# Key scores and window-cache copies moved to other stages, and the stick stage's sums taken in two parts

**Profiler page.** One profiled execution on the slowest core, in us unless ns is written; L12 is line 12 of the kernel. 1 busy time (PEld: TensorE's weight loads), 2 busy tenths in 40 slices (PEclk: granted clock), 3 DMA queues, 4 the chain that ended last, 5 costly groups with the idle time before them and its releaser, 6 DMA issues. The chain is left out here.

```text
span 2568.9 us, 35831 instructions
## 1 busy us (share of the span) xinstructions
PE 2226.1 (87%) x13110; PEld 1733.2 (67%) x13110; DVE 999.5 (39%) x1700; ACT 684.6 (27%) x1156; POOL 819.2 (32%) x770
## 2 busy tenths in 40 slices
PE   7999988295489787999899692799999999999994
PEld 6778766275233345888745460789889889889884
DVE  3000587455799963111012441233333333333331
ACT  6221221054244443111011100133233233233331
POOL 2130332000255541111000046345455445454542
PEclk9999999577599998999999796899999999999997
DMA  6746533422677775110132222799999999999996
GB/s 204 242 157 228 189 119 109 154 74 91 208 221 238 239 225 164 33 32 18 55 134 91 73 65 70 283 321 327 318 324 325 318 322 329 317 323 322 323 320 174
DMA packets 180975, 519.03 MB, mean 202 GB/s; under 512 B 22509, under 2 KB 78270, under 8 KB 154438
## 3 DMA queue, kind: packets, MB, share of 16 engines
q1 hardware_dynamic: 137678, 415.45, 47.1%
q0 software_dynamic: 33984, 86.60, 13.5%
q10 hardware_dynamic: 9216, 15.73, 1.8%
HBM read 441.79 MB, written 124.13 MB: 220 GB/s over the span
## 5 line engine op out<-in xcount | busy, mean ns | idle before, releaser
L2108 PE MATMUL pG_e<-xT,w_e 128*128 128x160 f32 x4224 | 627.5, 302 | 2.2 <-issue 1.3
L2108 PEld LDWEIGHTS pG_e<-xT,w_e 128*128 128x128 f32 x4224 | 586.8, 197 | 29.4 <-issue 27.6
L2208 DVE TENSOR_TENSOR w_e_lo<-w_e,w_e_hi 128x2048 fp32r<-128x2048 f32 x66 | 151.4, 2293 | 336.1 <-ACT w_e_hi L2155 336.1
L498 PE MATMUL pP<-wring,hT_hi 128*128 128x512 f32 (+2 forms) x576 | 225.7, 392 | 5.6 <-POOL wring L301 4.6
L500 PE MATMUL pP<-wring,hT_lo 128*128 128x512 f32 (+2 forms) x576 | 220.2, 382 | 0.0
L499 PE MATMUL pP<-wring,hT_hi 128*128 128x512 f32 (+2 forms) x576 | 220.0, 382 | 0.0
L2057 POOL DMA_INDIRECT x_scratch<-y_e,target x66 | 106.7, 1616 | 341.9 <-ACT y_tail L2175 341.9
L2155 ACT ACTIVATE w_e_hi<-w_e 128x2048 fp32r<-128x2048 f32 x66 | 126.1, 1911 | 328.4 <-DMA w_e<-in_w_e_down 328.4
L2198 DVE COPY xT<-pX 128x512 f32<-128x512 f32 x132 | 90.8, 688 | 233.1 <-PE pX L2092 233.1
L301 POOL TENSOR_TENSOR wring<-turned,wring 128x512 fp32r<-128x512 f32 (+1 forms) x64 | 84.1, 1354 | 211.0 <-ACT wring L335 211.0
L1395 PE MATMUL pG<-hg_hi,wg_hi 128*128 128x344 f32 x384 | 130.3, 339 | 15.2 <-DVE hg_lo L1447 15.2
(11 more groups left out here) (269 smaller groups left out, 3719.9 us busy)
## 6 DMA issues: line engine op xcount, KB each, us to landing
w_e<-in_w_e_gate SPq DMA_DIRECT2D x66, 1024.0 KB, 8.0
w_e<-in_w_e_up SPq DMA_DIRECT2D x66, 1024.0 KB, 12.9
w_e<-in_w_e_down SPq DMA_DIRECT2D x66, 1024.0 KB, 6.9
turned<-in_cache_sb_kv SPq DMA_DIRECT2D x128, 256.0 KB, 3.0
vbuf<-in_cache_sb_kv SPq DMA_DIRECT2D x128, 256.0 KB, 3.0
out<-in_cache_win_kv SPq DMA_DIRECT2D x8, 4094.0 KB, 18.6
turned<-in_w_in ACTq DMA_DIRECT2D x56, 256.0 KB, 5.2
turned<-in_w_in SPq DMA_DIRECT2D x16, 512.0 KB, 4.1
```

The lines of the kernel that those rows point to most:

```text
L498: pe.matmul(pP[:m, i % 4, :w], hi, w_hi(u), start=(c == 0), stop=False)
L2108: last = pe.matmul(pG[:, k, f * BLK:(f + 1) * BLK], wv[:, c, f, :], xT[:, r, c, :], start=(c == 0), stop=(c == KC - 1))
L2208: dve.tensor_tensor(wlo[:, r, :], w[:, r, 2, :], whi[:, r, :].bitcast(F32), ALU.subtract).then_inc(wlo_ready, 1)
```

**Old kernel.**

| what | value |
|---|---|
| median of 3 runs | 2565.33 us (2563.4 to 2576.54) |
| the profiled execution's own time | 2571.16 us |
| its span in the profile | 2568.9 us |
| TensorE busy in the span | 2226.1 us (87%) |
| VectorE busy | 999.5 us (39%) |
| ScalarE busy | 684.6 us (27%) |
| GpSimd busy | 819.2 us (32%) |
| DMA, mean over the span | 202 GB/s |
| mean granted clock of TensorE | 0.927 |

**Computes.**

```python
def project_inputs(h, pos, w_in, qn_g, kn_g):
    sq, sk, sv, dq, dk, dv, ga, gb = jnp.split(h @ w_in, offs, axis=-1)
    dq = rope(rmsnorm(dq.reshape(B, S, n_dil, HEAD_DIM), qn_g), pos).reshape(grp)
    dk = rope(rmsnorm(dk.reshape(B, S, n_dil, HEAD_DIM), kn_g), pos).reshape(grp)
    ...

def stick_breaking(q, k, v, q_pos, k_pos, bias):
    z = jnp.einsum('bqhd,bkhd->bhqk', q, k) * HEAD_DIM ** -0.5
    z = z + bias[None, :, None, None]
    causal = (k_pos[None, :] < q_pos[:, None])[None, None]
    log_stay = jnp.where(causal, jax.nn.log_sigmoid(-z), 0.0)
    between = lax.cumsum(log_stay, axis=3, reverse=True) - log_stay
    a = jnp.where(causal, jnp.exp(jax.nn.log_sigmoid(z) + between), 0.0)
    return jnp.einsum('bhqk,bkhd->bqhd', a, v)

def stick_breaking_sample(q, k, v, bias, pool, page_table):
    past = pool[page_table].reshape(DB, past_len, 2, H, D)
    ...
    kv = jnp.concatenate([past, new], axis=1)
    o = stick_breaking(q, kv[:, :, 0], kv[:, :, 1], past_len + jnp.arange(T), jnp.arange(past_len + T), bias)
    return o, new

def dilated_step(q, k_new, v_new, buf, window, dil):
    kv = jnp.concatenate([buf, jnp.stack([k_new, v_new], axis=2)], axis=1)
    ...
    return o, lse.transpose(0, 2, 1), kv[:, kv.shape[1] - keep:]
```

**Modification.** Three things move. The scores of the cached keys (load, product with the query, reduction over each head) go from the stick stage to the projection, into its items 10 to 41; their 1,024 columns are stored to DRAM and read back in the stick stage. The copies of the window caches go from the projection's sync queue to ScalarE's queue in the gate stage, one sample after every second item. The stick stage's ring of value pages has 3 slots instead of 4. In the stick stage's sums, each float32 matmul with ntri or nones becomes two fp32r matmuls, on a high and a low part of its moving data: ScalarE makes the high part of soft, VectorE its low part and both parts of later.

```diff
+    NPC = NPAGES // GP
+    NKB = 2
+    NCH = NS * NPC
+    C0 = NT + 1
...
+        kbuf = turned[:, 8:12, :].rearrange("p (n b) (j d) -> p n (b j) d", n=NKB, d=SBW)
+        prod = turned[:, 12:14, :].rearrange("p b (j d) -> p (b j) d", d=SBW)
+        q = turned[:, 14, :].rearrange("p (n d) -> p n d", n=2)
+        s_z = turned[:, 15, :].rearrange("p (s a h) -> p s a h", s=NS, h=SBH)
...
-                def move_windows(s):
-                    for g in range(NG):
-                        src = caches[g][0, s].rearrange("w a h d -> (w a h d)")[2 * GW:]
-                        dst = win_s[g][0, s].rearrange("w a h d -> (w a h d)")[:(WIN[g] - 1) * 2 * GW]
-                        sp.dma_start(dst.rearrange("(p n) -> p n", p=P), src.rearrange("(p n) -> p n", p=P)).then_inc(copies_out, 16)
+                def load_keys(n):
+                    s, c = divmod(n, NPC)
+                    if n >= NKB:
+                        sp.wait_ge(s_prod_ready, n - NKB + 1)
+                    if c == 0:
+                        sp.dma_start(q[:, s % 2, :], sc["samp"][s:s + 1, 0:SBW].broadcast_to([P, SBW])).then_inc(q_in[s % 2], 16)
+                    for j in range(GP):
+                        pg = sp.value_load(pages[0:1, n * GP + j:n * GP + j + 1], min_val=0, max_val=n_pool - 1)
+                        sp.dma_start(kbuf[:, n % NKB, j, :], pool_kv[bass.ds(pg, 1), :, 0, :].rearrange("n p d -> (n p) d")).then_inc(k_in[n % NKB], 16)
...
-                    if t == 3:
-                        move_windows(i // NT)
+                    if i == NT - 1:
+                        sp.wait_ge(stored[i % NSTAGE], store_value[i])
+                        for u in range(2):
+                            sp.wait_ge(ht_out[u], 16 * len(range(u, NT, 2)))
+                        sp.wait_ge(pages_in, 16)
+                    if 0 <= i - (C0 - 1) < NCH:
+                        load_keys(i - (C0 - 1))
+                    if i == C0 + NCH + 1:
+                        sp.wait_ge(s_score_ready, NCH)
+                        sp.dma_start(sc["sz"], turned[:, 15, :]).then_inc(sz_out, 16)
...
                         act.wait_ge(turn_psum, n_turned[j + 1])
+                        if n == 3 and t == 0:
+                            act.wait_ge(s_score_ready, NCH)
+                        if n == 4 and t == 0:
+                            act.wait_ge(sz_out, 16)
                         act.activation(turned[:, TURN_BASE[n]:TURN_BASE[n] + 4, t * P:(t + 1) * P],
...
+                def score_keys(n):
+                    s, c = divmod(n, NPC)
+                    if c == 0:
+                        dve.wait_ge(q_in[s % 2], 16 * (s // 2 + 1))
+                    dve.wait_ge(k_in[n % NKB], 16 * GP * (n // NKB + 1))
+                    if n:
+                        dve.wait_ge(s_score_ready, n)
+                    dve.tensor_tensor(prod, kbuf[:, n % NKB], q[:, s % 2, :].unsqueeze(1).broadcast_to([P, GP, SBW]),
+                                      ALU.mult).then_inc(s_prod_ready, 1)
+                    dve.wait_ge(s_prod_ready, n + 1)
+                    dve.tensor_reduce(s_z[:, s, c * GP:(c + 1) * GP, :].rearrange("p a h -> p (a h)"),
+                                      prod.rearrange("p a (h d) -> p (a h) d", d=HD), AX_X, ALU.add).then_inc(s_score_ready, 1)
...
+                    if 0 <= i - C0 < NCH:
+                        score_keys(i - C0)
...
-    NKB, NVB = 4, 4
-    V_LAG = 7
+    NVB = 3
     L = 5
-    PRODUCT = [0, 1, 2, 3]
-    SCORE = [1, 2, 3, 4]
-    LOW, LN, SOFT, SUMS, LOGIT, PROB = L, L + 1, L + 2, L + 3, L + 4, L + 5
-    VALUES = [L + 5, L + 6, L + 7, L + 8]
+    LOW, LN, SOFT, SUMS, LOGIT, PROB = 1, 2, 3, 4, 5, 6
+    VALUES = [6, 7, 8, 9]
     FOLD, GATHER = VALUES[-1] + 1, VALUES[-1] + 2
...
+        soft_hi = sb("soft_hi", [P, R, 2, QC], F32R)
+        soft_lo = sb("soft_lo", [P, R, 2, QC], F32R)
+        later_hi = sb("later_hi", [P, 2, 2, QC], F32R)
+        later_lo = sb("later_lo", [P, 2, 2, QC], F32R)
+        ntri_r = sb("ntri_r", [P, P], F32R)
+        nones_r = sb("nones_r", [P, P], F32R)
+        VW = NVB * GP * SBW
+        vbuf = spare[:, :VW].rearrange("p (n j d) -> p n j d", n=NVB, j=GP)
+        v = spare[:, VW:VW + S // P * SBW].rearrange("p (t d) -> p t d", d=SBW)
...
+                sp.dma_start(s_z[:, :, :, :].rearrange("p s a h -> p (s a h)"), sc["sz"]).then_inc(z_in, 16)
...
+                for m in range(NS * NPC):
+                    if m >= NVB:
+                        sp.wait_ge(s_v_used, m - NVB + 1)
+                    for j in range(GP):
+                        pg = sp.value_load(pages[0:1, m * GP + j:m * GP + j + 1], min_val=0, max_val=n_pool - 1)
+                        sp.dma_start(vbuf[:, m % NVB, j, :], pool_kv[bass.ds(pg, 1), :, 1, :].rearrange("n p d -> (n p) d")).then_inc(vs_in[m % NVB], 16)
...
                         if j >= R:
-                            dve.wait_ge(sums_ready, j - R + 1)
                             dve.wait_ge(later_ready, j - R + 1)
...
-                    for c in range(NPC):
-                        s = at(i, SCORE[c])
-                        if s is not None:
-                            n = s * NPC + c
-                            dve.wait_ge(s_prod_ready, n + 1)
-                            if s >= 2:
-                                dve.wait_ge(s_logit_ready, s - 1)
-                            dve.tensor_reduce(s_z[:, s % 2, c * GP:(c + 1) * GP, :].rearrange("p a h -> p (a h)"),
-                                              prod[:, :, :].rearrange("p a (h d) -> p (a h) d", d=HD), AX_X, ALU.add).then_inc(s_score_ready, 1)
...
-                    for c in range(NPC):
-                        s = at(i, PRODUCT[c])
-                        if s is not None:
-                            n = s * NPC + c
-                            if c == 0:
-                                dve.wait_ge(q_in[s % 2], 16 * (s // 2 + 1))
-                            dve.wait_ge(k_in[n % NKB], 16 * GP * (n // NKB + 1))
-                            if n:
-                                dve.wait_ge(s_score_ready, n)
-                            dve.tensor_tensor(prod[:, :, :], kbuf[:, n % NKB], q[:, s % 2, :].unsqueeze(1).broadcast_to([P, GP, SBW]),
-                                              ALU.mult).then_inc(s_prod_ready, 1)
+                    j = i - 1
+                    if 0 <= j < NI:
+                        it = items[j]
+                        off = it["off"]
+                        dve.wait_ge(soft_hi_ready, j + 1)
+                        if j >= R:
+                            dve.wait_ge(sums_ready, j - R + 1)
+                        dve.tensor_tensor(soft_lo[:, j % R, :, off:], soft[:, j % R, :, off:], soft_hi[:, j % R, :, off:].bitcast(F32),
+                                          ALU.subtract).then_inc(soft_lo_ready, 1)
+                        if not it["last"]:
+                            kk = it["kb"] % 2
+                            dve.wait_ge(later_ready, j + 1)
+                            dve.tensor_copy(later_hi[:, kk, :, off:], later[:, kk, :, off:]).then_inc(later_hi_ready, 1)
+                            dve.wait_ge(later_hi_ready, n_kept[j + 1])
+                            dve.tensor_tensor(later_lo[:, kk, :, off:], later[:, kk, :, off:], later_hi[:, kk, :, off:].bitcast(F32),
+                                              ALU.subtract).then_inc(later_lo_ready, 1)
                     s = at(i, LOW)
...
-                        if i:
-                            pool.wait_ge(sums_ready, i)
+                        if n_kept[max(0, i - 1)]:
+                            pool.wait_ge(later_lo_ready, n_kept[i - 1])
...
+                    j = i - 1
+                    if 0 <= j < NI:
+                        off = items[j]["off"]
+                        act.wait_ge(soft_ready, j + 1)
+                        if items[j]["diag"]:
+                            act.wait_ge(soft_masked, n_diag[j + 1])
+                        if j >= R:
+                            act.wait_ge(sums_ready, j - R + 1)
+                        act.activation(soft_hi[:, j % R, :, off:], soft[:, j % R, :, off:], ACT.Copy).then_inc(soft_hi_ready, 1)
...
-                        pe.wait_ge(soft_ready, j + 1)
-                        if it["diag"]:
-                            pe.wait_ge(soft_masked, n_diag[j + 1])
+                        if not it["first"] and prev < QC:
+                            pe.wait_ge(soft_ready, j + 1)
+                            pe.wait_ge(later_lo_ready, n_kept[j])
+                            for par in range(2):
+                                for part in (later_hi, later_lo):
+                                    pe.matmul(pZ[:, j % RZ, par, prev:], nones_r[:, :], part[:, 1 - it["kb"] % 2, par, prev:],
+                                              start=False, stop=True, skip_group_check=True)
+                        pe.wait_ge(soft_lo_ready, j + 1)
                         for par in range(2):
```

(67 more changed lines are left out.)

35 lines of the change are left out of this document (8 added, 27 removed).

**Outcome.** The edit cost 2.2% of the run time.

The changed kernel takes 2621.5 us (median of 8 runs, 2618.37 to 2625.59), the kernel before 2564.87 us on the same chips (8 runs, 2563.01 to 2576.54). The ratio is 1.0218, with a 95% interval of 1.0202 to 1.0233: 57 us slower. The profiled execution took 2617.27 us, its span is 2615.1 us, which is 46.2 us more than the span of before.

What follows compares the result with a forecast made beforehand. The prediction took VectorE to set the stick stage's pace: 2565 - 53 (stick stage) + 6 (3 us each for projection and gate stage) = 2518 us, with a range of 2485 to 2548 us.

Steps and rivals of the forecast that it cites:

- moving the key scores frees the stick stage: Stick stage: the two key-score operations, 77.3 and 72.8 us of VectorE, leave it, 150 us less.
- VectorE still sets the pace: Stick stage: VectorE, at about 219 us of work and today's 84% use, makes the stage 262 us, 53 us less.
- 1.12 ns a column: Stick stage: VectorE subtractions at 2,293 ns per 2,048 columns, so 41 us for soft's low part, 32 us for later's.
- TensorE saves 70 us: Stick stage: TensorE loses perhaps half of its ntri and nones sums, about 70 us, and ends near 190.
- the named way to a slower kernel: Stick stage: TensorE's clock could fall to half, making the stage 346 us and the kernel near 2600; slower's chance 0.06.
- 4.7 us of scoring per item of about 6 us hides behind TensorE: Projection items 10 to 41: scoring is hidden; 3 us added for a later start of some weights.
- the copies fit in the gate stage: Gate stage: 44 MB of cache copies take 131 us on DMA engines at 6%, and fit; 3 us added.

**Why the prediction was wrong.**

The prediction was 2518 us with a range of 2485 to 2548 us, and 0.86 for faster. Measured were 2621.5 us against 2564.9 us.

The main cause is the two-part sums of the stick stage. With them alone undone, and all moves kept, the kernel took 2528.5 us, 1.5% less than before, and the stage 255 us; with them it takes 344 us. So the moves alone gave 36 us, and the two-part sums cost 93 us.

Point by point:

- **Right: moving the key scores frees the stick stage.** 150 us of VectorE's work left it, and without the two-part sums the stage fell from 316 to 255 us. TensorE then filled it, busy 242 of 254 us. The step was even undersized: the forecast gained 53 us with the two-part sums in it, and the moves alone gained 62.
- **Wrong, the step that failed: "VectorE still sets the pace ...; at today's 84% use the stage takes 219 / 0.84 = 262 us".** The work was judged nearly right (237 us measured, 219 forecast), but VectorE was then busy for 69% of the stage: the 84% was carried over from a stage with another order of waits. The change put VectorE's soft_lo between soft and the sums, and in VectorE's program it stands behind low of a later item. low waits for that item's key-query matmul, this one for prob to free one of three slots in PSUM, prob for the sums, and the sums for soft_lo: a ring of one tick, 6.7 to 7.8 us for a full one at full clock, in which each engine waits for the other. In the kernel before, the sums followed soft, which stands ahead of low, so there was no such ring. The measurements that show it (the stage's times are from one trace each): soft in two parts alone made the stage 48 us longer than no parts, later in two parts alone 15 us, though the first leaves VectorE less to do (165 against 187 us). With soft alone in two parts, exchanging soft_lo and low took 13 us from the stage and 17 us from the kernel. In the changed kernel, moving one other link (the key-query matmul ahead of the value matmul) took 12.6 us from the kernel; the stage's 7 us are no more than it differs between kernels with the same stick code (344 to 351 us).
- **Part of the 89 us that the two-part sums cost in the stage is the granted clock's.** It fell from 0.91 before to 0.82, while it was 0.99 without the two-part sums. Ticks of 512-column items took 7.2 us at full clock and 8.3 us where it was half for a part; without the two-part sums, at full clock, they took 6.2 us. Taking the excess of the slower ticks over those at full clock for each width of item gives an estimate of 30 to 35 us for the clock. The rest, 54 to 59 us, is the ring at full clock, the turns with GpSimd that are told below included. That these ticks were longer because of the clock is argued from the lengths of TensorE's own work (the ntri sums of an item took 1.20 us at full clock, 2.04 us at half); no run changed the clock alone.
- **Missed: soft_lo and GpSimd's addition take turns.** The forecast took 1.12 ns a column from a place where GpSimd did no such work. In the changed kernel soft_lo took 1.73 us for 1,024 columns on the mean and 61 us in all where 41 were forecast: alone it took 1.22 us, and in the 12 of 24 cases in which it met GpSimd's addition it ended 1.08 us after that had ended; with that addition cut to one column it took 1.22 us and the stage was 11 us shorter. The Trainium skill says, in "GPSIMD Engine Reference", section "8. Key points", that GpSimd shares its SBUF interfaces with VectorE and that there is contention with VectorE instructions that have two SBUF inputs or run in a 2-port mode. The trace agrees for two inputs, and shows it as a full wait. The two halves of the two-part sums cost 48 us (soft) and 15 us (later) when each is alone and 89 us together, 26 more than their sum. This conflict can explain 11 of the 26. How the rest comes about was not separated. The granted clock is a candidate: the reckoning by ticks gives it about 11 us with soft alone and 1 us with later alone, against the 30 to 35 us with both. With both, soft of the next item also stands behind later_hi and later_lo, so that GpSimd's addition comes later in the tick.
- **Wrong: TensorE saves 70 us.** The forecast let the sums shrink by half. At full clock the ntri sums of a 512-column item took 1.20 us instead of 1.98, and over all items, by their lengths at full clock, the saving is an estimated 43 us. TensorE's busy time in the stage hardly fell at all (260 us before, 255 after), as half clock stretched a part of it, and it waited 83 us for soft_lo.
- **Partly right, partly luck: the named way to a slower kernel.** The forecast gave 346 us for the stage if TensorE sat at half clock with 190 us of work. The stage took 344 us, but not that way: TensorE had half clock in about 125 of them only, and stood idle for 89. That the two numbers agree is chance; that the clock would fall and cost time was right.
- **Wrong: "4.7 us of scoring per item of about 6 us hides behind TensorE", with 3 us for its price.** The projection lost 32 us. Half of it came from GpSimd's low parts of the weights, which TensorE waits for at the start of each weight group: they and VectorE's two-input product slowed each other. With a one-input operation of the same length in its place the projection ended 16 us earlier, and the first 37 items lost nothing. The other half lay in nine items that are half as wide: they took 2.8 us before, while the sync queue needs at least 4.5 us to issue four page loads and two stores, and the stores, for which ScalarE waits, stand behind the loads. With the scoring cut to an eighth the projection still ended 15 us late, so VectorE's work is not what holds these items up; whether it is the issuing of the loads or their transfers was not separated. The forecast had used the mean item, 6 us, for items of two widths.
- **Right: the copies fit in the gate stage.** Its matmuls took 272.3 us before and after, with the DMA engines at 0.78 instead of 0.06.
- **Not foreseen: 12 us won between the projection and the stick stage.** The prompt-window part ran 9 us faster, at a granted clock of 0.94 instead of 0.84. Why the clock was higher there was not tried.

The account of the profiled spans in us: +32.3 in the projection, -11.5 in the window stages, -61.6 (moves) and +88.9 (two-part sums) in the stick stage, -1.9 in the rest, together the 46.2 measured. The medians differ by 57 us, 10 more than the spans of the two profiled executions, of which the one before was 6 us above its median and the other 4 us below.

**What to carry to other kernels.**

In a pipeline with a fixed order per engine, an operation added between a producer and its consumer is priced by the ring it closes: follow it through the program order of its engine until it comes back, and add up that ring, before adding up busy time. A use of 84% holds only for the order of waits that it was measured in. And when work moves into idle time of an engine, check the shortest item there, the queue that issues its transfers, and what the neighbour engine does in the same instants, above all GpSimd beside two-input VectorE work.

**What the runs showed of the hardware that was not expected.**

- Two-input operations of VectorE and GpSimd on SBUF did not share, they took turns: a 1,024-column soft_lo that began anywhere from 0.6 to 2.2 us into a 2.37 us addition of GpSimd ended 1.08 us after it, and GpSimd's 512-column subtraction took 1,809 ns on the mean beside two-input products (single ones 1.3 or 3.3 us) and 1,291 ns beside one-input reductions. VectorE's copy of 1,024 columns of later to fp32r took a turn too: 1.22 us instead of 0.69 us where it met GpSimd's mask of prob, and it ended 0.55 us after the mask.
- The copy of 1,024 float32 columns to fp32r took VectorE 0.69 us where GpSimd did nothing beside it, the subtraction with two inputs 1.23 us. The Trainium skill, "VectorE: DVE Perf Modes", section "The perf-mode tier table (the rule you actually need)", gives tensor_copy and tensor_scalar on float32 data in SBUF a 2x mode and tensor_tensor on float32 data none; the ratio here, 1.8, agrees.
- Issuing one page load whose address comes from a register took the sync queue 0.9 to 1.0 us (3.65 to 4.1 us for four), a store with a fixed address mostly 0.43 us.
- TensorE's sums of one 512-column item (four records in the trace, either way) took 1.98 us in float32 and 1.20 us as two fp32r matmuls on a high and a low part, both at full clock; at half clock the latter took 2.04 us.
